# Running the smaller experts of six of eight pairs in plain fp32, two at a time, in the two column halves of TensorE

### Which function is being tuned?

```python
def moe(h2, router_w, router_b, w1, w3, w2):      # 16 experts in 4 groups of 4, d_ff 512
    scores = jax.nn.sigmoid(h2 @ router_w)
    biased = (scores + router_b).reshape(n_tok, N_GROUPS, EXPERTS_PER_GROUP)
    group_score = jnp.sum(lax.top_k(biased, GROUP_SCORE_K)[0], axis=-1)
    gidx = jnp.argmax(group_score, axis=-1)       # one group for each token
    _, loc = lax.top_k(in_group, TOP_K)           # two experts of that group
    gates = sel / jnp.sum(sel, axis=-1, keepdims=True)
    ...
    def run_block(args):
        tok, g, e = args
        xb = h2[tok]
        y = (jax.nn.silu(xb @ w1[e]) * (xb @ w3[e])) @ w2[e]
        return y * g[:, None]
```

### What was edited?

- The first two pairs run as before. For pairs 2 to 7 of each layer the chip counts the tokens of both experts; the one with more becomes `big`, the other `small`. VectorE computes their numbers (`big_id`, `small_id`), gates and slots in that order, and the SyncE queue reads the numbers into registers and fetches the weights of these experts from an address that depends on the register.
- The slots of every second pair are counted from the end, so that the smaller expert of the even pair has slots 0 to 63 and that of the odd pair slots 64 to 127.
- A big expert runs as all did before. The small experts of two pairs run together: each matmul takes 64 token columns as the stationary operand and a piece of weights as it came (plain fp32, no split), and writes to one half of the partitions of a bank; the matmuls of the two experts alternate.
- Their hidden vectors are transposed once for both (`us`), and their results are added to the tokens by a scatter of their own, so that a unit of two pairs has three scatters and not two. `xs` is the sum of the two parts of the gathered tokens, computed by VectorE.
- The host gives the router's columns in another order (first members, then second members).

```diff
@@ -26,6 +26,9 @@
 PAIRS = [(8 * h + j, 8 * h + j + 4) for h in range(2) for j in range(4)]
 NP = len(PAIRS)
 NQ = NP // 2
+HALF = 64
+BY_MEMBER = [e for m in range(2) for e in (pair[m] for pair in PAIRS)]
+STEPS, DOWNS, SPLIT_STEPS, HOTS = 4 + 3 * (NQ - 1), 2 + 3 * (NQ - 1), 4 + 2 * (NQ - 1), 2 + NQ - 1
 
 SHAPES = {
...
@@ -134,17 +140,49 @@
         by_rows(*groups[-1][1])
 
     def moe(l):
-        for p in range(NP):
+        def up(name, ex):
+            by_cols(name, (l, ex), D, 0, 512)
+
+        def small_up(name, u):
+            for r in (0, 512):
+                for p in (2 * u, 2 * u + 1):
+                    plan.append(((name, (l, ("small", p)), r, 0), False, 4, 512))
+
+        def small_down(u):
+            for r in (0, 256):
+                for p in (2 * u, 2 * u + 1):
+                    plan.append((("ex_w2", (l, ("small", p)), r, 0), False, 2, D))
+
+        for p in range(2):
             a, b = PAIRS[p]
-            by_cols("ex_w1", (l, a), D, 0, 512)
+            up("ex_w1", a)
             if p:
                 for ex in PAIRS[p - 1]:
                     by_rows("ex_w2", (l, ex), 0, 4)
-            by_cols("ex_w3", (l, a), D, 0, 512)
-            by_cols("ex_w1", (l, b), D, 0, 512)
-            by_cols("ex_w3", (l, b), D, 0, 512)
-        for ex in PAIRS[-1]:
-            by_rows("ex_w2", (l, ex), 0, 4)
+            up("ex_w3", a)
+            up("ex_w1", b)
+            up("ex_w3", b)
+        for u in range(1, NQ):
+            a, b = ("big", 2 * u), ("big", 2 * u + 1)
+            up("ex_w1", a)
+            if u == 1:
+                for ex in PAIRS[1]:
+                    by_rows("ex_w2", (l, ex), 0, 4)
+            else:
+                by_rows("ex_w2", (l, ("big", 2 * u - 2)), 0, 4)
+            up("ex_w3", a)
+            if u > 1:
+                by_rows("ex_w2", (l, ("big", 2 * u - 1)), 0, 4)
+            up("ex_w1", b)
+            if u > 1:
+                small_down(u - 1)
+            up("ex_w3", b)
+            small_up("ex_w1", u)
+            if u == NQ - 1:
+                by_rows("ex_w2", (l, a), 0, 4)
+            small_up("ex_w3", u)
+        by_rows("ex_w2", (l, ("big", NP - 1)), 0, 4)
+        small_down(NQ - 1)
 
     def ffn(l, pre):
         feed([(((pre + "_w_gate_2", (l,)), (pre + "_w_up_2", (l,)), g * 512, 512 if g < 5 else 256),
...
+        ygs = [x[:, 0:4, :].rearrange("p a b -> p (a b)") for x in hT]
+        GT = over("GT", 9216, 3, 2, 128)
         gr = over("gr", 9984, 2, NE, 2)
-        ms = sb("ms", 160)
-        flag = sb("flag", 8, dt=mybir.dt.int32)
+        us = sb("us", 4, 128)
+        xs = mrow[:, :, :].rearrange("p a b -> p (a b)").rearrange("p (c s) -> p c s", c=KC)
+        ms = sb("ms", 256)
+        flag = sb("flag", 32, dt=mybir.dt.int32)
...
+            chosen = {}
+
+            def expert(l, which, p):
+                if (l, which, p) not in chosen:
+                    e.wait_ge(S("flag"), l + 1)
+                    ids = big_id if which == "big" else small_id
+                    chosen[l, which, p] = e.value_load(ids[0:1, p:p + 1], min_val=0, max_val=NE - 1)
+                return chosen[l, which, p]
 
             for i, (key, is_split, k, n) in enumerate(plan):
                 if i == W.where["ev_in_w", (0,), 0, 0] + 5:
@@ -602,7 +669,7 @@
                     continue
                 a = A[key[0]]
                 for ix in key[1]:
-                    a = a[ix]
+                    a = a[bass.ds(expert(key[1][0], *ix), 1)][0] if isinstance(ix, tuple) else a[ix]
                 r0, c0 = key[2:]
...
+                def small_hidden(u, b):
+                    e.wait_ge(S("hid_T"), step_n(l, u, 2))
+                    e.activation(us[:, :, :].rearrange("p f c -> p (f c)"), banks[b][:, :], ACT.Copy).then_inc(S("ug_hi"), 1)
+
...
+                counts = ms[:, 216:232]
+                first_n, second_n = counts[:, 0:8], counts[:, 8:16]
+                chain(e.tensor_copy(counts, banks[0][:, 32:48]))
+                own.did(tt(swap[:, 2:8], second_n[:, 2:8], first_n[:, 2:8], ALU.is_gt))
+                seen = own.did(tt(later[:, 2:8], second_n[:, 2:8], first_n[:, 2:8], ALU.is_gt))
+                gates_of = [v2(em, 16)[:, :, 8 * m:8 * m + 8] for m in range(2)]
+                diff, slot = sm(192, 16), sm(128, 32)
+                diffed = own.did(tt(v2(diff, 8), gates_of[1], gates_of[0], ALU.subtract))
+                own.see(seen)
+                own.did(stt(shift[:, 0:8], later, 1.0, second_n, ALU.is_lt, ALU.mult))
+                shifted = own.did(tt(shift[:, 8:16], later, first_n, ALU.mult))
+                own.see(diffed)
+                diffed = own.did(tt(v2(diff, 8), v2(diff, 8), bc(swap, 2), ALU.mult))
+                e.wait_ge(S("counted"), 2 * l + 2)
+                own.see(shifted)
+                placed = own.did(stt(v2(slot, 16), v2(banks[1][:, 0:32], 16), 1.0, bc(shift, 2), ALU.add, ALU.add))
+                own.see(diffed)
+                ordered = v2(by_order, 16).rearrange("p t (n m) -> p t n m", m=2)
+                own.did(tt(ordered[:, :, :, 0], gates_of[0], v2(diff, 8), ALU.add))
+                own.see(placed)
+                placed = own.did(tt(place, slot, mask, ALU.mult))
+                tt(ordered[:, :, :, 1], gates_of[1], v2(diff, 8), ALU.subtract).then_inc(S("gates"), 1)
+                own.see(placed)
+                place2, pp2 = v2(place, 16), v2(pp, 8)
+                chain(stt(pp2, place2[:, :, 0:8], -1.0, place2[:, :, 8:16], ALU.add, ALU.add))
...
-                e.wait_ge(S("counted"), 2 * l + 2)
-                chain(e.tensor_reduce(ms[:, 128:129], banks[0][:, 32:40], X, ALU.max))
+                total = ms[:, 208:216]
+                own.did(tt(total, first_n, second_n, ALU.add))
+                stt(big_id, swap, 4.0, C["expert"][:, 0:8], ALU.mult, ALU.add)
+                stt(small_id, swap, -4.0, C["expert"][:, 8:16], ALU.mult, ALU.add)
+                own.did(ts(cap[:, 2:8], later[:, 2:8], -float(HALF), float(CAP), ALU.mult, ALU.add))
+                own.did(ts(cap[:, 10:16], later[:, 2:8], float(HALF), float(CAP - HALF), ALU.mult, ALU.add))
+                own.see()
+                chain(e.tensor_reduce(ms[:, 128:129], total, X, ALU.max))
                 ts(flag[:, 0:1], ms[:, 128:129], float(CAP), None, ALU.is_gt).then_inc(S("flag"), 1)
...
+                    final = u == NQ - 1
+                    split_to(at["ex_w1", 0] - 1)
+                    if u == 1:
+                        hidden(0, 3, 1, 2)
+                    e.wait_ge(S("hid_T"), step_n(l, *((u - 1, 2) if u > 1 else (0, 3))))
+                    own.did(e.tensor_reduce(gg[:, 4 * u:4 * u + 4], banks[1][:, 0:8].rearrange("p (a n) -> p a n", a=4), X, ALU.add))
+                    own.see()
...
+                    if u > 1:
+                        split_to(was["ex_w2", 1] - 1)
+                        split_to(was["ex_w2", 1])
+                        down(u - 1, 1)
+                    split_to(at["ex_w1", 1] - 1)
+                    if u > 1:
+                        e.wait_ge(S("used"), ends_of(l, u - 1)["ex_w3", 2] + 1)
+                    else:
+                        e.wait_ge(S("mod_sum"), UPTO[("m0", "odd")[l]])
+                    e.wait_ge(S("xg_lo"), x_n(l, u, 1, 1))
+                    hi, lo = (x.rearrange("p c (n s) -> p c n s", n=4)[:, :, 0:4:3, :].bitcast(F32) for x in xg[u % 2])
+                    tt(xs.rearrange("p c (n s) -> p c n s", n=2), hi, lo, ALU.add)
+                    hidden(u, 0, 0, 2)
+                    split_to(at["ex_w1", 1])
+                    if u > 1:
...
@@ -2250,18 +2465,11 @@
                 b = banks[1]
                 e.wait_ge(S("mask"), l + 1)
                 m0, m1 = (mask[:, NE * th:NE * (th + 1)] for th in range(2))
+                mm(e, banks[0][:, 32:48], ones, m0, True, False)
+                mm(e, banks[0][:, 32:48], ones, m1, False, True).then_inc(S("counted"), 1)
                 mm(e, b[:, 0:16], C["below"], m0, True, False)
                 mm(e, b[:, 16:32], ones, m0, False, False)
-                mm(e, b[:, 16:32], C["below"], m1, False, False)
-                for m_ in (m0, m1):
-                    ins = mm(e, member(b[:, 0:32], 4, 1).rearrange("p (t h) j -> p t h j", t=2), ones,
-                             bc(member(m_, 2, 0), 2), False, m_ is m1)
-                ins.then_inc(S("counted"), 1)
-                for n, part_ in enumerate((m0, m1)):
-                    for k in range(2):
-                        ins = mm(e, banks[0][:, 32:40].rearrange("p (h j) -> p h j", j=4), ones, member(part_, 2, k),
...
+                def small_rows_times(name, u, b, between=None):
+                    for r in (0, 512):
+                        _, k, (wa,) = take(name, (l, ("small", 2 * u)), r, 0)
+                        _, k, (wb,) = take(name, (l, ("small", 2 * u + 1)), r, 0)
+                        for c in range(k):
+                            for n, w in enumerate((wa, wb)):
```

(197 more changed lines are left out.)

292 lines of the change are left out of this document (171 added, 121 removed).

### What did one profiled run look like?

One profiled execution on the slowest core, in us unless ns is written; L12 is line 12 of the kernel. 1 busy time (PEld: TensorE's weight loads), 2 busy tenths in 40 slices (PEclk: granted clock), 3 DMA queues, 4 the chain that ended last, 5 costly groups with the idle time before them and its releaser, 6 DMA issues.

```text
span 1929.7 us, 27028 instructions
## 1 busy us (share of the span) xinstructions
PE 1866.8 (97%) x11137; PEld 1598.7 (83%) x11137; DVE 1339.0 (69%) x1742; ACT 1102.1 (57%) x1467; POOL 54.5 (3%) x54
## 2 busy tenths in 40 slices
PE   6999999999899999999899999999999999999998
PEld 3856788888697888888799987899989998789997
DVE  2795788888777788888765556665557565656655
ACT  3454677777677677777554446654445444655443
POOL 0000011000000011000000000000000000000000
PEclk8989899999999899999999999999999999989999
DMA  9759699989877699989755564355655555435551
GB/s 368 243 197 343 251 334 343 341 307 350 322 275 252 219 335 341 338 310 349 267 175 188 190 201 159 110 178 194 197 188 179 181 195 191 160 102 176 190 189 47
DMA packets 209323, 456.99 MB, mean 237 GB/s; under 512 B 8848, under 2 KB 20776, under 8 KB 209192
## 3 DMA queue, kind: packets, MB, share of 16 engines
q1 hardware_dynamic: 206416, 451.74, 67.1%
q10 hardware_dynamic: 2776, 3.43, 0.5%
HBM read 454.09 MB, written 1.05 MB: 236 GB/s over the span
## 4 chain that ended last, share of the span: by engine, by line
PE 90%; DVE 4%; ACT 4%; issue 1%; DMA 1%; SPq 0%; POOL 0%; ACTq 0%; DVEq 0%; POOLq 0%
PE bank L322 88%; PE bank L2002 2%; DVE rest L664 1%; DMA raw<-in_mod_w 1%; PE bank L2306 1%; DVE arena L1265 1%; DVE arena L1257 1%; ACT round L647 1%; ACT arena L780 0%; ACT arena L1146 0%; DVE htokl L1257 0%; ACT hTh L814 0%; DVE xres L1257 0%; DVE hTl L1257 0%; DVE catTl L1257 0%
## 5 line engine op out<-in xcount | busy, mean ns | idle before, releaser
L664 DVE TENSOR_TENSOR rest<-raw,round 128x1024 fp32r<-128x1024 f32 (+1 forms) x760 | 888.6, 1218 | 257.0 <-ACT round L647 256.7
L647 ACT ACTIVATE round<-raw 128x1024 fp32r<-128x1024 f32 (+1 forms) x760 | 759.0, 1050 | 390.1 <-PE bank L322 388.3
L322 PE MATMUL bank<-hTh,round 128*128 128x256 f32 x1600 | 449.4, 281 | 6.6 <-DVE rest L664 3.4
L322 PE MATMUL bank<-hTl,round 128*128 128x256 f32 x1600 | 446.9, 279 | 0.0
L322 PE MATMUL bank<-hTh,rest 128*128 128x256 f32 x1600 | 446.8, 279 | 0.0
L322 PEld LDWEIGHTS bank<-hTh,round 128*128 128x128 f32 x1600 | 302.7, 189 | 13.3 <-issue 7.8
L322 PEld LDWEIGHTS bank<-hTl,round 128*128 128x128 f32 x1600 | 303.5, 190 | 1.2 <-issue 0.5
L322 PEld LDWEIGHTS bank<-hTh,rest 128*128 128x128 f32 x1600 | 303.7, 190 | 0.0
L322 PE MATMUL bank<-round,hTh 128*128 128x512 f32 x464 | 186.2, 401 | 7.2 <-DVE hTl L1257 3.0
L322 PE MATMUL bank<-round,hTl 128*128 128x512 f32 x464 | 182.5, 393 | 0.0
L322 PE MATMUL bank<-rest,hTh 128*128 128x512 f32 x464 | 181.8, 392 | 0.0
(11 more groups left out here) (220 smaller groups left out, 2173.4 us busy)
## 6 DMA issues: line engine op xcount, KB each, us to landing
raw<-in_ex_w SPq DMA_DIRECT2D x192, 1024.0 KB, 5.4
raw<-in_mod_w SPq DMA_DIRECT2D x48, 1024.0 KB, 7.3
raw<-in_ffn_w_gate SPq DMA_DIRECT2D x44, 1024.0 KB, 5.0
raw<-in_ffn_w_up SPq DMA_DIRECT2D x44, 1024.0 KB, 5.1
raw<-in_ffn_w_down SPq DMA_DIRECT2D x44, 1024.0 KB, 4.8
raw<-in_w_in SPq DMA_DIRECT2D x20, 1024.0 KB, 5.0
raw<-in_ev_in_w SPq DMA_DIRECT2D x10, 1024.0 KB, 11.7
raw<-in_od_in_w SPq DMA_DIRECT2D x8, 1024.0 KB, 5.2
```

Source lines behind the costliest of these rows:

```text
L322: return e.matmul(o, l, r, start=start, stop=stop, skip_group_check=True)
L647: e.activation(hi[:, h], raw[:, h], ACT.Copy).then_inc(S("hi"), 1)
L664: e.tensor_tensor(lo[:, h], raw[:, h], hi[:, h].bitcast(F32), ALU.subtract).then_inc(S("lo"), 1)
```

### What were the times without the change?

| | |
|---|---|
| time, median of 3 runs | 1925.13 us (1924.59 to 1926.43) |
| span of the profiled execution | 1929.7 us; its own time isn't among the three |
| TensorE matmul busy | 1866.8 us, 97% |
| VectorE busy | 1339.0 us, 69% |
| ScalarE busy | 1102.1 us, 57% |
| read from HBM | 454.09 MB, 236 GB/s over the span |
| share of the chain of waits that lies on TensorE | 90% |

### Faster or slower?

New time over old: 1.0212, so slower.

The changed kernel took 1969.42 us (median of 4, 1964.4 to 1973.5), the kernel before 1924.95 us (median of 4). The ratio is 1.0212, with a 95% interval of 1.0172 to 1.0251: slower by 44.5 us, where 26 us less had been forecast. The interval lies clear of 1, but it doesn't tell whether the loss is above 2%.

The account below looks back on a forecast made before the run. DMA was taken to bound the expert stages at 69 to 73 us a unit; six units save 18 to 42 us, some 30, less about 5 us for routing and waits, giving 1899 us, range 1872 to 1926.

Parts of the forecast that it names:

- TensorE's work falls by 10 us in a unit of two pairs: Expert stages: weight matmuls 11.3 us less, extra scatter 1.8 us more, fewer transposes half a microsecond less; 60 us in six units.
- The feared case: Small experts' two halves don't run side by side: a unit costs TensorE 12 us more, about 1998 us; slower given 0.15.
- The row from which that 0.91 us was taken: Profile row read as sixteen plain matmuls, four side by side in column quarters, in 3.64 us: 0.91 us per parallel group.
- DMA becomes the limit, a unit saves 3 to 7 us: Expert stages: 25.2 MB a unit takes DMA 69 to 73 us, against TensorE's 76 before; 18 to 42 us saved in six.
- The 364 GB/s that set the bound: DMA's fastest stretch, at a share of 0.99; at this rate a unit's 24 pieces take 69.1 us.
- about 5 us for the longer routing: Taken off the saving for routing ahead of the first gather and waits where small pieces are used faster than they land.

### Why was the prediction wrong?

The main cause of the 44.5 us is that ScalarE and VectorE, which split weight pieces ahead of TensorE, stand before a piece that hasn't landed, while TensorE waits for a copy of 0.6 us behind it in their programs. With such copies put ahead of the splits, and nothing computed in another way, the kernel took 1914.56 us and not 1969.42 us. The second cause is the address of the ring of weight pieces, which the new tiles moved by some 2.5 KB: the kernel before with only its tiles moved took 1939.66 us against 1926.48 us. With both removed the changed kernel took 1898.34 us, 28 us less than the kernel before; the address adds 16 us to that and the order 55 us, which gives the loss.

Point by point:

- "TensorE's work falls by 10 us in a unit of two pairs" (a unit is two pairs of experts; six units changed) was nearly right. With the order mended TensorE's busy time in the two expert stages fell from 622.2 to 567.6 us, 9.1 us for a unit. Eight small matmuls, four on each half, took 3.65 us. The trace prints them as x16, as each plain fp32 matmul leaves two records (the 192 of w1 and w3 are printed x384). That is 0.91 us for a pair, as forecast. The Trainium skill counts four passes for true fp32 ("FP8 and Floating Point Precision", TensorE Precision Notes); four times the 0.23 us from one split matmul to the next is 0.92 us, and the 0.91 us for two plain ones side by side agree. The feared case, that the halves run one after the other, didn't happen: a pair would then have cost 1.83 us.
- The row from which that 0.91 us was taken was misread twice, and the errors cancelled. It showed sixteen records in 3.64 us, taken as sixteen matmuls at full clock; it was eight, at a granted clock of 0.54 in 519 to 525 us. At 0.96 the same sixteen records took 1.92 us. The kernel before in these two stretches (the granted clock is the number behind the busy times):

```profile
519.00:525.00 6.00, 4.58 (x21) 1.60 (x22) 2.66 (x4) 4.45 (x8) 1.21 (x4) 0.54 0.19 57
526.00:529.00 3.00, 2.90 (x24) 1.22 (x22) 2.08 (x3) 2.85 (x5) 0.00 (x0) 0.96 1.05 402
```

```profile
526.97 1.92 PE L322 MATMUL bank<-raw,cond 128*32 128x512 f32 x16
```

- "DMA becomes the limit, a unit saves 3 to 7 us" came out in its size for the change itself, but its mechanism isn't shown. With the order mended, the two stages take 295.1 + 295.7 us against 314.9 + 315.2 us before, 39 us less or 6.6 us for each of six units. DMA ran at 360 to 368 GB/s with a share of 0.97 to 0.99 in two stretches of 60 us, but at 338 GB/s and 0.91 over the first stage, while TensorE was busy for 96% of it. The 364 GB/s that set the bound was no ceiling: the row at 526 us above has 402 GB/s in the kernel before. At that rate 24 pieces would take an estimated 63 us, less than TensorE's 66. What is missing from 9.1 us a unit is idle time of TensorE, 23 us in the two stages against 8 before, and only 4.1 us in each stage was one wait for a split piece. As the change stands, TensorE's holes make DMA idle as well, and it moved 298 to 317 GB/s.
- The step that failed is the one that took off "about 5 us for the longer routing" and for waits "while VectorE stands in program order behind splits of pieces still on their way". The mechanism was named and priced at a few microseconds, with no row behind the price. It cost 55 us. The sum lacked three facts. The small experts use a piece up in 1.83 us where a split one takes 2.75, and eight of them stand in a row, so the look-ahead of seven pieces reaches a piece whose slot has only just been freed: the one that ScalarE stood before from 396.1 us was issued at 399.2 and landed at 406.8. Both engines stop, and not only VectorE (ScalarE 54.3 us in eleven waits in 300 to 522 us). And behind each of the seven gaps of TensorE of over 6 us in the two stages the clock was granted at 0.50 to 0.62 in the next 4 us or so.
- The routing grew by nothing that shows: from the router's matmuls to the first gather it is 10.0 us in both traces (191.0 to 201.0 and 196.1 to 206.1 us).
- The placement of tiles wasn't thought of. It cost 13.2 us in the kernel before, 16.2 us in the changed kernel with the order mended and 21.7 us in the changed kernel as it is, mostly in stages that the change doesn't touch.
- The forecast of 1899 us is what the kernel takes with both causes removed (1898.3 us). That is luck and no merit of the sum: it forecast another kernel than the one that was run, and the range of 1872 to 1926 us left out the case that its own text had named.

Still open: why a ring 2.5 KB further on costs the 256-column matmuls 0.0044 us each on average (0.0065 in 1300 to 1370 us), how much of the loss lies in which of the reordered places, none of which was tried alone, and what limits the stages once the order is mended.

### What carries over to other kernels?

When a change makes one phase use its inputs up faster, look at what the helping engines have ahead of their small copies: a look-ahead fixed in pieces reaches further in time the faster pieces are used, and any engine that works in order then stops on a piece that can't be there. Put steps that the bottleneck engine waits for ahead of preparations for later, and price such a wait from the landing time of the piece, not as a remainder. And when a change adds or enlarges tiles, keep the old ones where they were, or time the old kernel with the tiles moved, before the rest is explained.

### What did the runs show of the hardware?

- The address of the ring of weight tiles matters: in 1300 to 1370 us the mean distance of fp32r matmuls of 256 columns, for which the ring holds the stationary operand, was 0.1135 us at one place and 0.120 us about 2.5 KB further on; that of 512 columns, for which it holds the moving operand, was 0.231 and 0.227 us. The kernel before lost 13.2 us by it.
- Transfers of 1 MB at addresses from a register ran as fast as any: 387 to 410 GB/s while TensorE waited, where the kernel before, with fixed addresses, reached 402 GB/s in 526 to 529 us. Both are above the 364 GB/s that had been taken for the fastest.
- A plain fp32 matmul leaves two records in the trace (384 records for 192 matmuls). Two of them in the two column halves took 0.91 us together for 512 columns at full clock; a group of four in quarters took 0.96 us at a granted clock of 0.96.
